# A 31-tap depthwise convolution taken from TensorE and VectorE together to VectorE alone, inside a two-layer three-branch decoder kernel on eight cores

**Profiler page.** How to read it: one execution, slowest core, us unless ns; L and a number is a source line. 1 busy time by engine, 2 the same in 40 slices (tenths; PEclk the granted TensorE clock), 3 DMA queues, 4 the chain that set the end, 5 groups by cost and what they waited for, 6 DMA issues and landing times.

```text
span 2855.5 us, 35050 instructions; the slowest of 8 cores (2850.5 to 2855.5 us)
## 1 busy us (share of the span) xinstructions
PE 2755.1 (96%) x15928; PEld 1547.2 (54%) x15928; DVE 968.4 (34%) x819; ACT 478.2 (17%) x653; POOL 214.6 (8%) x207
## 2 busy tenths in 40 slices
PE   4999999999999999999979999999999999999995
PEld 1666666666666666666645554455445654444442
DVE  4232111331267741212252220124124685212235
ACT  1000101111133321011120001011102334011111
POOL 0000000100000000001100000011000000000110
PEclk7999999999999999999989999999999999999997
DMA  6455555555542355556625555555555334556754
GB/s 160 61 72 74 74 74 76 67 73 74 74 52 38 45 74 74 74 74 80 76 31 74 74 74 78 82 71 73 74 76 73 45 45 60 76 78 80 89 68 135
DMA packets 350757, 208.75 MB, mean 73 GB/s; under 512 B 3856, under 2 KB 345872, under 8 KB 350608
## 3 DMA queue, kind: packets, MB, share of 16 engines
q0 software_dynamic: 345904, 188.85, 50.3%
q1 hardware_dynamic: 4704, 17.66, 1.9%
HBM read 386.95 MB, written 8.39 MB: 138 GB/s over the span
## 4 chain that ended last, share of the span: by engine, by line
PE 94%; DVE 3%; DMA 2%; ACT 1%; issue 0%; SPq 0%; DVEq 0%; ACTq 0%
PE psa L132 94%; DVE xn L132 1%; DVE Tt L132 1%; DMA par_s<-par 1%; ACT Tt L132 1%; DVE yb L132 0%; DMA outT<-Tt 0%; DMA icnt_s<-icnt 0%; SPq L132 0%; DVE h L132 0%; ACT L132 0%; DVEq L129 0%; ACTq L129 0%; SPq L129 0%
## 5 line engine op out<-in xcount | busy, mean ns | idle before, releaser
L132 PE MATMUL psa<-xn,ring 128*128 128x352 bf16 (+2 forms) x11520 | 1969.1, 332 | 26.1 <-DVE xn L132 22.7
L132 PEld LDWEIGHTS psa<-xn,ring 128*128 128x128 bf16 x11520 | 1118.3, 97 | 870.7 <-DVE xn L132 39.8
L132 DVE TENSOR_TENSOR Tt<-psa,Tt 128x1056 f32<-128x1056 f32 (+4 forms) x144 | 179.6, 1247 | 1040.5 <-PE psa L132 1011.8
L132 ACT ACTIVATE Tt<-psa 128x1056 f32<-128x1056 f32 (+2 forms) x224 | 233.7, 1043 | 1711.6 <-PE psa L132 1686.1
L132 PE MATMUL psa<-yb,ring 128*128 128x352 bf16 (+1 forms) x1920 | 343.4, 339 | 0.0
L132 DVE SCALAR_TENSOR_TENSOR Tt<-Tt,par_s 128x1056 f32<-128x1056 bf16 (+3 forms) x208 | 270.7, 1302 | 7.1
L132 POOL DMA_DIRECT2D ring<-w_in x120 | 137.5, 1146 | 1795.0 <-PE psa L132 1795.0
L132 PEld LDWEIGHTS psa<-yb,ring 128*128 128x128 bf16 x1920 | 186.4, 97 | 153.0
L132 PE MATMUL psa<-acc,ring 128*128 128x352 bf16 (+1 forms) x1280 | 226.6, 339 | 0.0
L132 PEld LDWEIGHTS psa<-acc,ring 128*128 128x128 bf16 x1280 | 124.3, 97 | 102.0
L132 DVE TENSOR_TENSOR acc<-psa,Tt 128x1056 bf16<-128x1056 f32 (+1 forms) x32 | 39.7, 1241 | 297.7 <-PE psa L132 297.7
(11 more groups left out here) (36 smaller groups left out, 473.7 us busy)
## 6 DMA issues: line engine op xcount, KB each, us to landing
ring<-w_in POOLq DMA_DIRECT2D x120, 1024.0 KB, 9.9
ring<-w_branch_out POOLq DMA_DIRECT2D x24, 1024.0 KB, 9.3
ring<-w_o POOLq DMA_DIRECT2D x16, 1024.0 KB, 10.8
ring<-w_ple_gate POOLq DMA_DIRECT2D x16, 1024.0 KB, 11.3
h<-xT SPq DMA_DIRECT2D x4, 2172.0 KB, 22.6
outT<-Tt SPq DMA_DIRECT2D x16, 512.0 KB, 4.6
side<-w_ple_proj POOLq DMA_DIRECT2D x16, 128.0 KB, 9.6
dgb<-pT POOLq DMA_DIRECT2D x2, 543.0 KB, 13.5
```

The costliest lines, as they stand in the source:

```text
L132: ins = getattr(eng, o.meth)(**o.kw)
```

**Old kernel.**

| what | before |
|---|---|
| time, median of 3 runs | 3025.16 us (2862.06 to 3131.09) |
| span of the profiled execution, slowest core | 2855.5 us |
| spans of the eight cores | 2850.5 to 2855.5 us |
| TensorE matmuls, busy | 2755.1 us (96%) |
| VectorE, busy | 968.4 us (34%) |
| ScalarE, busy | 478.2 us (17%) |
| GpSimd, busy | 214.6 us (8%) |
| mean granted TensorE clock, core 0 | 0.984 |
| chain that ended last | TensorE 94%, VectorE 3%, DMA 2%, ScalarE 1% |

**Task.**

```python
def hybrid_layer(h, p_i, ...):                                  # DEPTH = 2 layers, D = 2048, E = 1024
    xn = rms_norm(h, norm_g)
    proj = jnp.einsum("bsd,dc->bsc", xn, w_in)                  # 9 slices of E, then 3 gates of D
    a_in, a_b, a_c, a_z, b_in, b_z, c_val, c_gate, c_z, gates = jnp.split(proj, split_pts, axis=-1)
    # branch A: gated short convolution (3 taps)
    y_a = a_b * causal_dwconv(a_c * a_in, conv_a_w) * jax.nn.silu(a_z)
    # branch B: trailing means of 2, 4, 8, 16 tokens, per-group linear map
    pooled = causal_multiscale_pool(b_in.reshape(b, s, N_POOL_GROUPS, POOL_GROUP_WIDTH))
    y_b = jnp.einsum("bsgi,gio->bsgo", pooled, pool_w).reshape(b, s, e) * pool_scale * jax.nn.silu(b_z)
    # branch C: Conformer convolution (31 taps), LayerNorm, swish
    v = c_val * jax.nn.sigmoid(c_gate)
    v = causal_dwconv(v, conv_c_w) + conv_c_b
    y_c = jax.nn.silu(layer_norm(v, ln_c_g, ln_c_b)) * jax.nn.silu(c_z)
    up = jnp.einsum("bsne,ned->bsnd", jnp.stack([y_a, y_b, y_c], axis=2), w_branch_out)
    merged = jnp.sum(jax.nn.sigmoid(gates.reshape(b, s, N_BRANCH, d)) * up, axis=2)
    h = h + jnp.einsum("bsd,de->bse", merged, w_o)
    ple = jnp.einsum("bsp,pd->bsd", p_i, w_ple_proj)
    return h + jax.nn.sigmoid(jnp.einsum("bsd,de->bse", h, w_ple_gate)) * ple
# the output is rms_norm(h) after both layers
```

**Modification.** All 31 taps become VectorE operations (`conv_tap`), one queue entry each. The projections of the value and gate of branch C move to the head of the layer, ahead of branch A, and fill the queue `bgq` with 8 x 31 taps; calls `bg(n)` after the matmul groups of that stage, of branches A and B and of their two merges each take up to `n` taps from it; what is left is emitted ahead of the LayerNorm. The eight gated values live as bf16 in chunks 12 to 15 of `h`, the f32 sums in chunks 10 and 11; the last tap writes its result over the value. Ahead of the third merge chunks 10 to 15 are loaded again, from the input in layer 0 and in layer 1 from `h_keep` in HBM, which layer 0 writes at its end. The diagonal matrices and their identity are gone; the resource of a chunk of `h` becomes a pair of halves.

```diff
+    h_keep = nc.dram_tensor("h_keep", [6 * 128, TL], F32, kind="Internal").ap()
...
+        bgq = deque()
+
+        def bg(n):
+            for _ in range(min(n, len(bgq))):
+                bgq.popleft()()
+
+        def VH(i):
+            k = 12 + i // 2
+            v = h[:, k, :].bitcast(BF16)
+            return v[:, (i % 2) * TL:(i % 2 + 1) * TL], [r_h[k][i % 2]]
...
             def merge_branch(b):
...
                             ACT(v3(sg, R_out), pv(g, R_out), AF.Sigmoid, g.res, r_sg)
                             sgs.append((sg, r_sg))
+                            bg(3)
...
                             TT(acc[:, d, LO:TL], acc[:, d, LO:TL], t[:, LO:TL], ALU.add, [r_acc[d]] + r_t, [r_acc[d]])
+                        bg(1)
+
+            def conv_tap(i, k):
+                Vi, r_Vi = VH(i)
+                da, r_da = h[:, 10 + i % 2, :], r_h[10 + i % 2]
+                w = pcol(PB + 56 + i * 31 + k)
+                srcv = Vi[:, LO - 30 + k:TL - 30 + k]
+                if k == 0:
+                    TS(da[:, LO:TL], srcv, w, pcol(PB + 32 + i), ALU.mult, ALU.add, r_Vi + [r_par], r_da)
+                elif k < 30:
+                    STT(da[:, LO:TL], srcv, w, da[:, LO:TL], ALU.mult, ALU.add, r_Vi + r_da + [r_par], r_da)
+                else:
+                    STT(Vi[:, LO:TL], srcv, w, da[:, LO:TL], ALU.mult, ALU.add, r_Vi + r_da + [r_par], r_Vi)
+
+            for j in range(4):
+                u = [2 * j, 2 * j + 1]
+                SG = [TF(0), TF(1)]
+                slot = load_main(wl[:, 7 * E + u[0] * 128: 7 * E + u[0] * 128 + 256], 16)
+                for i in range(2):
+                    g = mm_group(proj_steps(slot, i * 128, xn, r_xn), R_in)
+                    ACT(v3(SG[i][0], R_in), pv(g, R_in), AF.Sigmoid, g.res, SG[i][1])
+                    bg(4)
+                slot = load_main(wl[:, 6 * E + u[0] * 128: 6 * E + u[0] * 128 + 256], 16)
+                for i in range(2):
+                    g = mm_group(proj_steps(slot, i * 128, xn, r_xn), R_in)
+                    Vi, r_Vi = VH(u[i])
+                    TT(v3(Vi, R_in), pv(g, R_in), v3(SG[i][0], R_in), ALU.mult, g.res + SG[i][1], r_Vi)
+                    bg(3)
+                    for k in range(31):
+                        bgq.append(lambda i=u[i], k=k: conv_tap(i, k))
...
```

In branch A `bg(3)` stands after the first, third and fourth group of each pair and `bg(1)` after the second; in branch B `bg(3)` stands after each silu group. The former convolution loop (`build_diag`, `chain`, `conv_mm`, `conv_evac` and the adds into `yb`) is taken out whole, and behind it:

```diff
             def cz_norm(ui, Z, r_Z):
...
-                TT(a[:, LO:TL], yb[:, ui, LO:TL], mu[:, LO:TL], ALU.subtract, [r_yb[ui]] + r_mu, r_a)
+                Vi, r_Vi = VH(ui)
+                TT(a[:, LO:TL], Vi[:, LO:TL], mu[:, LO:TL], ALU.subtract, r_Vi + r_mu, r_a)
...
+            bg(len(bgq))
             cz_slot = {0: load_main(wl[:, 8 * E: 8 * E + 256], 16)}
...
+            for k in range(10, 16):
+                if l == 0:
+                    DMA("sp", h[:, k, :], xT[k * 128:(k + 1) * 128, :], [], r_h[k], f"hr{k - 10}")
+                else:
+                    DMA("sp", h[:, k, :], h_keep[(k - 10) * 128:(k - 9) * 128, :], [r_keep[k - 10]], r_h[k], f"hr{k - 10}")
             merge_branch(2)
...
+                    if not last and oc >= 10:
+                        DMA("sp", h_keep[(oc - 10) * 128:(oc - 9) * 128, :], h[:, oc, :], r_h[oc], [r_keep[oc - 10]], f"hw{oc - 10}")
```

More of the change, by code:

```diff
@@ L1 @@
 from contextlib import ExitStack
+from collections import deque
 import numpy as np
@@ L161, in build_program @@
     icnt_d = nc.dram_tensor("icnt", [128, 64], F32, kind="ExternalInput").ap()
-    ident_d = nc.dram_tensor("ident", [128, 128], F32, kind="ExternalInput").ap()
     w_in = nc.dram_tensor("w_in", [DEPTH, D, IN_COLS], F32, kind="ExternalInput").ap()
@@ L168, in build_program @@
     w_pp = nc.dram_tensor("w_ple_proj", [DEPTH, PLE, D], F32, kind="ExternalInput").ap()
+    h_keep = nc.dram_tensor("h_keep", [6 * 128, TL], F32, kind="Internal").ap()
     outT = nc.dram_tensor("outT", [D, TOK], F32, kind="ExternalOutput").ap()
     S = Sched(nc)
-    dma_names = ["x0", "x1", "x2", "x3", "par", "ident", "p", "ring0", "ring1", "side0", "side1", "out0", "out1", "out2", "out3"]
+    dma_names = ["x0", "x1", "x2", "x3", "par", "p", "hw0", "hw1", "hw2", "hw3", "hw4", "hw5", "hr0", "hr1", "hr2", "hr3", "hr4", "hr5", "ring0", "ring1", "side0", "side1", "out0", "out1", "out2", "out3"]
     def ACT(out, in_, func, reads, writes, **kw):
@@ L205, in build_program @@
         side = ec(nc.sbuf_tensor("side", [128, 2, 2, 256], BF16))
-        dgb = ec(nc.sbuf_tensor("dgb", [128, 31 * 128], BF16))
+        pTs = ec(nc.sbuf_tensor("pTs", [128, 2, TL], BF16))
         par = ec(nc.sbuf_tensor("par_s", [128, NPAR], F32))
         icnt = ec(nc.sbuf_tensor("icnt_s", [128, 64], F32))
-        ident = ec(nc.sbuf_tensor("ident_s", [128, 128], BF16))
         ones = ec(nc.sbuf_tensor("ones_s", [128, 128], BF16))
@@ L217, in build_program @@
         r_bank = [Res(f"bank{i}") for i in range(8)]
-        r_h = [Res(f"h{k}") for k in range(16)]
+        r_h = [[Res(f"h{k}a"), Res(f"h{k}b")] for k in range(16)]
+        r_keep = [Res(f"keep{k}") for k in range(6)]
         r_xn = [Res(f"xn{k}") for k in range(16)]
@@ L223, in build_program @@
         r_side = [Res("side0"), Res("side1")]
-        r_dgk = [Res(f"dg{k}") for k in range(31)]
+        r_p = Res("p")
         r_par = Res("par")
-        r_ident = Res("ident")
         r_ones = Res("ones")
@@ L231, in build_program @@
         r_out = [Res(f"out{k}") for k in range(16)]
-        dg = dgb[:, :].rearrange("p (k c) -> p k c", c=128)
-        pTs = dgb[:, 0:2 * TL].rearrange("p (k t) -> p k t", t=TL)
+        bgq = deque()
[6 more added lines that the diff above has]
+            return v[:, (i % 2) * TL:(i % 2 + 1) * TL], [r_h[k][i % 2]]
         def TF(i):
@@ L273, in load_main @@
             state["ring"] ^= 1
-            hold = [r_h[11]] if state.setdefault("n_main", 0) < 2 else []
+            hold = r_h[11] if state.setdefault("n_main", 0) < 2 else []
             state["n_main"] += 1
@@ L305, in build_program @@
             DMA("sp", h[:, 4 * i4:4 * i4 + 4, :], xT[512 * i4:512 * i4 + 512, :].rearrange("(k p) t -> p k t", p=128), [],
-                r_h[4 * i4:4 * i4 + 4], f"x{i4}")
+                [r for k in range(4 * i4, 4 * i4 + 4) for r in r_h[k]], f"x{i4}")
         DMA("sp", par[:, :], par_d, [], [r_par], "par")
         DMA("sp", icnt[:, :], icnt_d, [], [r_par], "par")
-        DMA("pool", ident[:, :], ident_d, [r_h[11]], [r_ident], "ident")
         S.op("dve", "memset", dict(ap=ones[:, :], constant=1.0), [], [r_ones])
@@ L314, in rms_sq @@
                 sq, r_sq = TB(5, (k // 2) % 2)
-                ACT(sq[:, R.lo:TL], h[:, k, R.lo:TL], AF.Square, [r_h[k]], r_sq)
+                ACT(sq[:, R.lo:TL], h[:, k, R.lo:TL], AF.Square, r_h[k], r_sq)
             else:
                 sq, r_sq = TB(4, (k // 2) % 2)
-                TT(sq[:, R.lo:TL], h[:, k, R.lo:TL], h[:, k, R.lo:TL], ALU.mult, [r_h[k]], r_sq)
+                TT(sq[:, R.lo:TL], h[:, k, R.lo:TL], h[:, k, R.lo:TL], ALU.mult, r_h[k], r_sq)
             return sq, r_sq
@@ L350, in build_program @@
                 STT(xn[:, k, R_in.lo:TL], h[:, k, R_in.lo:TL], pcol(l * 16 + k), rs[:, R_in.lo:TL], ALU.mult, ALU.mult,
-                    [r_h[k], r_par] + r_rs, [r_xn[k]])
+                    r_h[k] + [r_par] + r_rs, [r_xn[k]])
             def merge_branch(b):
@@ L450, in build_program @@
             merge_branch(1)
[L452 to L503, removed]
@@ L516, in cz_norm @@
                 TT(yb[:, ui, LO:TL], s[:, LO:TL], Z[:, LO:TL], ALU.mult, r_s + r_Z, [r_yb[ui]])
+            bg(len(bgq))
             cz_slot = {0: load_main(wl[:, 8 * E: 8 * E + 256], 16)}
             pre = [cz_proj(0, 0), cz_proj(0, 1)]
-            steps = [(ones[:, :], yb[:, k, :], 0, [r_ones, r_yb[k]]) for k in range(8)]
+            steps = [(ones[:, :], VH(k)[0], 0, [r_ones] + VH(k)[1]) for k in range(8)]
             g1 = mm_group(steps, R_out)
@@ L525, in build_program @@
             for k in range(8):
+                Vk, r_Vk = VH(k)
                 if k % 2 == 0:
                     sq, r_sq = TB(5, (k // 2) % 2)
-                    ACT(sq[:, LO:TL], yb[:, k, LO:TL], AF.Square, [r_yb[k]], r_sq)
+                    ACT(sq[:, LO:TL], Vk[:, LO:TL], AF.Square, r_Vk, r_sq)
                 else:
                     sq, r_sq = TB(4, (k // 2) % 2)
-                    TT(sq[:, LO:TL], yb[:, k, LO:TL], yb[:, k, LO:TL], ALU.mult, [r_yb[k]], r_sq)
+                    TT(sq[:, LO:TL], Vk[:, LO:TL], Vk[:, LO:TL], ALU.mult, r_Vk, r_sq)
                 for tt in range(R_out.nt):
@@ L555, in build_program @@
                     g = mm_group(proj_steps(slot, i * 128, acc, r_acc), R_out)
-                    TT(v3(h[:, oc, :], R_out), pv(g, R_out), v3(h[:, oc, :], R_out), ALU.add, g.res + [r_h[oc]], [r_h[oc]])
-                    ACT(xn[:, oc, LO:TL], h[:, oc, LO:TL], AF.Copy, [r_h[oc]], [r_xn[oc]])
-            DMA("pool", pTs, pT[l].rearrange("(k p) t -> p k t", p=128), [], r_dgk, "p")
```

(14 more changed lines are left out.)

**Effect.** Run time went down by 4.7%.

| what | before | after |
|---|---|---|
| time, lowest of the runs | 2862.06 us | 2729.39 us |
| time, median of 4 runs | 2943.78 us | 2732.38 us |
| ratio after / before | | 0.9531 (95% interval 0.9492 to 0.9570) |
| span of the profiled execution, slowest core | 2855.5 us | 2732.3 us |
| TensorE matmuls, busy | 2755.1 us | 2620.0 us |

Of before two of the four runs, of after one (2905.42 us) were longer by several per cent on the cores of one die; the ratio leaves them out and is the number to go by. It is worth 0.0469 x 2862 = 134 us, with the interval 123 to 145 us.

What follows compares the result with a forecast made beforehand. The prediction took TensorE to bound the kernel: the profiled span of 2855.5 us less 136 us of removed matmuls gives 2719, plus some 15 us for late evacuations, forecast as 2735 us, between 2695 and 2900.

Steps and rivals of the forecast that it cites:

- TensorE sets the time, so its removed matmuls are the gain: All five stretches of layer 0: TensorE's matmuls leave next to no gap; removing the convolution's 760 saves 136.1 us.
- VectorE has room for 304 more taps: Branches A and B with merges: VectorE idles 547 us together; a layer's 248 taps need 327 us, 401 us more at most overall.
- The taps are paced so that evacuations are not held up: Beside each 48-matmul group of 7.3 us, VectorE gets three taps and an evacuation, 5.2 us, or four taps, 5.3 us.
- The tight place that was named: Second merge's up-projections: 24 matmuls, 3.7 us, against a tap and two operations, 3.8 us; slack of earlier gate groups absorbs it.
- the strongest way to slower: Taps ahead of evacuations in VectorE's order hold TensorE one tap at some 270 groups: 356 us, 3075 us; slower by over 2%: 0.04.
- Some 15 us added for late evacuations: In branch B and the merges, late evacuations were to add some 15 us to the 2719 us sum.
- The reload has a whole merge to land in: Reloading six chunks was said to have a whole merge to land in; no time was given for it.

**Why the prediction was right.**

The prediction was 2735 us between 2695 and 2900, faster at 0.88; it came to 2732 us, 0.9531 of before. The mechanism held; that the sum came out within 3 us is in part luck, as its last term shows.

**TensorE sets the time, so its removed matmuls are the gain: right, and the main cause.** In the kernel before, the 760 convolution matmuls (456 of 352 columns and 304 of 512) took 136.1 us of TensorE with no idle before them; the change made the kernel 134 us shorter (123 to 145). With as many matmuls of the same shapes put back into the changed kernel, and everything else left as the change has it, the time was 1.0027 of the kernel before (0.9992 to 1.0062): the whole gain was gone. The price of one matmul is that of any other of its shape: in the run that kept two of the 31 taps, the projections' matmuls with 352 columns took 997.8 us / 6528 = 153 ns and those with 512 columns 669.7 us / 3072 = 218 ns, so 456 x 0.153 + 304 x 0.218 = 136 us.

The Trainium skill (TensorE: Matmul & The Clock Gate, section Back-to-back issue gap) gives N / 2.4 + 2.5 ns for a single matmul's gap at the full clock; an estimate by it is 456 x 149.2 + 304 x 215.8 ns = 134 us. The traces come out within 2% of it, at 136.1 us. The same section of the Trainium skill calls this the gap of an isolated matmul and gives 131 ns at 512 columns for a sustained stream of weight loads and matmuls; the stream measured here took 218 ns, so for this kernel the measurement decides against that figure.

**VectorE has room for 304 more taps: right.** The forecast was 401 us more work for VectorE at most; its busy time rose by 368 us, to 49% of the span, and in stretches of the same length in both branches and their merges TensorE did as many matmuls as before, within 1% in three of the four and 2.5% more in the first (which had some idle time before the change). With 29 of the 31 taps left out, 592 us less work, the kernel took 0.9535 of before, against 0.9531 with all of them.

**The taps are paced so that evacuations are not held up: right, and the gain hangs on their being spread.** An evacuation is the operation that reads a finished group of matmuls out of PSUM and so frees its banks for TensorE. The calls give VectorE at most four taps, 5.3 us, for each group of 7.3 us of matmuls. The tight place that was named, the second merge's up-projections (3.7 us of matmuls against 3.8 us on VectorE), hardly held TensorE up: in that merge in layer 0 it waited 1.0 us in all, and the last tap ended at 824 us, over 90 us ahead of the first matmul of the LayerNorm. With the same taps emitted at once behind each value, 41 us of them stood ahead of the next evacuation; TensorE waited 360.8 us for these, and the kernel took 3153 us, 10% more than before. So the strongest way to slower that the prediction named, taps ahead of evacuations in VectorE's order, is a real mechanism, here as 15 waits of up to 33 us. The prediction priced it as one tap's delay at every group, 3075 us; with the spreading that does not happen: TensorE's waits for what VectorE evacuates are 12.7 us at most, 10.9 before. The run without spreading also crowds all taps of a layer into its first stage, so it shows that the spreading is needed, not which pace is just enough.

**Some 15 us added for late evacuations: the term was wrong, and its size about right by luck.** TensorE's waits for evacuations grew by some 2 us, not 15. The spans shrank by 123 us on the slowest core and by about 128 us on the median one (2852.7 to about 2725), so 8 to 13 of the 136 us are missing there, but not for the taps: without 29 of the 31 the ratio was 0.9535, with all of them 0.9531. About 4 us lie ahead of all this: TensorE's first long stretch began at 70.9 us on the median core, 66.9 before, because the small table of counts, which the first norm waits for, landed later. On the slowest core a first weight load added a wait of 3.3 us. Putting back the identity's load, which the change had removed ahead of the weight loads, left the start at 70.2 us, so that is not the reason, and the kernel with the matmuls put back began at 67.0 us with the same first transfers. That kernel's cores took 2857.2 us at the median, 4.5 us more than before with as many matmuls and the same start (one profile each), so some 4 us are neither the matmuls, the taps nor the start. What they are stays open; they are small beside the interval of the ratio.

**The reload has a whole merge to land in: nothing speaks against it.** The six loads landed in 4.9 us at the median in layer 0 and 4.7 us in layer 1, and the additions that read these chunks wait for TensorE alone, 183.9 us in both kernels. A run without the reloads was not made.

**What was not weighed: whether a busy VectorE slows the weight loads that GpSimd issues.** No sign of it shows: a load of `w_in` landed in 10.2 us at the median with all taps, 10.7 with two of them, 9.9 before. The Trainium skill (SBUF — State Buffer, section SBUF: two separate sides) warns that a VectorE operation in a two-port mode keeps GpSimd from writing the descriptors of its transfers. Whether these taps run in such a mode no trace here says; the landing times show no such block.

**What to carry to other kernels.**

When one engine is busy for 96% of the span with hardly a wait, work taken off it is worth its busy time, and the question is only whether the engine that gets it can hide it. Total idle time does not answer that: here the same taps cost nothing when they were handed out a few at a time over five stages, and some 420 us when all 31 of a chunk stood ahead of the next evacuation in VectorE's program order and all chunks fell into one stage. What worked was to pace them by the group of matmuls, at less than the group's own length, and to pull them from a queue that reaches across stages. How far the pace could be raised was not measured.

**What was not expected of the hardware.**

- After a stall TensorE paid twice. In the run without spreading it did 13 matmuls of 362 columns in 3.71 us (285 ns each) at a granted clock of 0.50, the lower of its two levels (1.2 of 2.4 GHz), after 29 us of standing still; in the 22 us behind that the clock was 0.96 and a matmul took 162 ns. Over the span TensorE's busy time was 2658.9 us for 15168 matmuls, against 2625.1 us for as many in the run with two taps: the mean granted clock was 0.924 against 0.985. So 34 us of the lost time are the clock's; the rest is standing still: TensorE's waits were 462 us against 69 us, and 34 + 392 us make up the 426 us between the two spans (3151.8 and 2725.6 us).
- The start of a run moves by some 4 us on the median core (66.9 to 70.9 us), always 22.7 us behind the landing of a small table, and not with the order of the first loads as far as it was tried.
- Median landing times of the weight loads differ by 2 us between runs (10.2 us in the changed kernel, 12.2 us with the matmuls put back), and TensorE waited for them 3.3 and 3.9 us in all.
